# A hybrid attention and convolution FFN layer in fp32 on eight cores: the FFN groups of the last two blocks reordered, the last weight slots in parts, the final norm computed another way

**Trace summary.** How to read it: one execution, slowest core, us unless ns; L and a number is a source line. 1 busy time by engine, 2 the same in 40 slices (tenths; PEclk the granted TensorE clock), 3 DMA queues, 4 the chain that set the end, 5 groups by cost and what they waited for, 6 DMA issues and landing times.

```text
span 648.6 us, 6783 instructions; the slowest of 8 cores (640.9 to 648.6 us)
## 1 busy us (share of the span) xinstructions
PE 594.9 (92%) x2566; PEld 376.8 (58%) x2566; DVE 430.2 (66%) x496; ACT 369.1 (57%) x425; POOL 69.2 (11%) x51
## 2 busy tenths in 40 slices
PE   8899999999998999999999989898988888978883
PEld 6788744469996664546464736464644536354462
DVE  3996659878779696566566565663737548273784
ACT  5653375677788675365565555553617446272674
POOL 0771000000003001101000010101010101001012
PEclk9999999989999999999998989998998998989898
DMA  7965699899999999999999999999999999999961
GB/s 240 340 230 184 214 321 347 287 294 332 331 303 330 326 305 320 341 342 339 348 339 334 342 345 342 345 327 340 345 345 344 337 331 346 344 347 338 336 221 35
DMA packets 29504, 201.97 MB, mean 311 GB/s; under 512 B 3326, under 2 KB 3710, under 8 KB 5790
## 3 DMA queue, kind: packets, MB, share of 16 engines
q1 hardware_dynamic: 29216, 200.21, 91.6%
q0 software_dynamic: 176, 1.07, 0.7%
q10 hardware_dynamic: 80, 0.26, 0.2%
HBM read 201.00 MB, written 0.52 MB: 311 GB/s over the span
## 4 chain that ended last, share of the span: by engine, by line
PE 58%; DMA 22%; DVE 8%; ACT 5%; issue 4%; POOL 1%; SPq 1%; POOLq 0%; ACTq 0%; DVEq 0%
DMA raw_own<-ws 17%; PE ps L1495 16%; PE ps L1385 8%; PE ps L1386 8%; PE ps L1387 8%; PE ps L1513 6%; DMA raw_turned<-ws 5%; PE ps L1505 4%; PE ps L1395 3%; DVE low_own L975 2%; ACT whi_extra L691 1%; DVE conv L1261 1%; ACT whi L691 1%; PE ps L1432 1%; ACT conv L855 1%
## 5 line engine op out<-in xcount | busy, mean ns | idle before, releaser
L975 DVE TENSOR_TENSOR low_own<-raw_own,whi 128x1024 fp32r<-128x1024 f32 (+2 forms) x76 | 117.4, 1558 | 82.8 <-ACT whi L691 82.4
L691 ACT ACTIVATE whi<-raw_own 128x1024 fp32r<-128x1024 f32 (+2 forms) x76 | 98.0, 1301 | 72.3 <-DMA raw_own<-ws 31.8
L1495 PE MATMUL ps<-raw_own,query_rows 128*66 128x512 f32 x160 | 73.2, 604 | 0.0
L643 POOL TENSOR_TENSOR silu<-silu,rstd_bcast 128x256 f32<-128x256 f32 x11 | 22.7, 2061 | 342.2 <-ACT silu L862 342.2
L1495 PEld LDWEIGHTS ps<-raw_own,query_rows 128*66 128x66 f32 x160 | 22.4, 143 | 41.2 <-issue 40.2
L1513 PE MATMUL ps<-whi,hiddenT 128*128 128x512 f32 x88 | 40.1, 455 | 5.6 <-DVE hiddenT L1278 5.6
L1385 PE MATMUL ps<-uT_hi,whi 128*128 128x512 f32 (+1 forms) x96 | 34.2, 357 | 3.8 <-DVE low_own L975 3.8
L1505 PE MATMUL ps<-whi,ub 128*128 128x512 f32 x88 | 36.4, 414 | 0.1
L1387 PE MATMUL ps<-uT_lo,whi 128*128 128x512 f32 (+1 forms) x96 | 33.9, 353 | 0.0
L1513 PE MATMUL ps<-low_own,hiddenT 128*128 128x512 f32 x80 | 33.0, 412 | 0.0
L1505 PE MATMUL ps<-whi_last,ub 128*128 128x512 f32 x44 | 19.9, 453 | 14.2 <-DVE low_late L975 3.6
(11 more groups left out here) (376 smaller groups left out, 1502.2 us busy)
## 6 DMA issues: line engine op xcount, KB each, us to landing
raw_own<-ws SPq DMA_DIRECT2D x86, 1024.0 KB, 20.1
raw_late<-ws SPq DMA_DIRECT2D x18, 1024.0 KB, 29.1
raw_decay<-ws SPq DMA_DIRECT2D x10, 1024.0 KB, 23.0
raw_sums<-ws SPq DMA_DIRECT2D x10, 1024.0 KB, 27.2
raw_scored<-ws SPq DMA_DIRECT2D x10, 1024.0 KB, 27.3
raw_keys<-ws SPq DMA_DIRECT2D x9, 1024.0 KB, 26.7
raw_gated<-ws SPq DMA_DIRECT2D x9, 1024.0 KB, 27.4
raw_mixed<-ws SPq DMA_DIRECT2D x8, 1024.0 KB, 31.8
```

Of the source, the lines that this page charges most:

```text
L643: pool.tensor_tensor(sg[:, :, :], sg[:, :, :], rB2[:, 0:OWN].rearrange("p (o t) -> p o t", o=1) .broadcast_to([P, 4, OWN]), ALU.mult).then ...
L691: act.activation(piece(whi, p), piece(raw, p), ACT.Copy).then_inc(hi_done, 1)
L975: dve.tensor_tensor(piece(low, p), piece(raw, p), piece(whi, p).bitcast(F32), ALU.subtract).then_inc(lo_done, 1)
L1495: ins = pe.matmul(ps[0][0:Q, :], uf[:, kt, :], unsplit(w, c), start=first, stop=last, skip_group_check=True)
```

**Starting point.**

- measured, median of 3 runs: 654.76 us (653.96 to 654.78)
- profiled execution, slowest core (core 5), first to last instruction: 648.6 us
- the other seven cores in it: 640.9 to 645.0 us
- TensorE, VectorE, ScalarE, GpSimd busy: 92%, 66%, 57%, 11%
- DMA engines from 560 to 600 us: busy share 1.00, 344 GB/s
- bytes read from HBM by that core: 201.00 MB, 311 GB/s over the span
- granted TensorE clock, mean of that core: 0.974

**Computes.**

```python
D_MODEL, SEQ, D_FF, CONV_WIDTH = 2048, 512, 5632, 3      # all float32, one layer

def reference(x, ...):
    h = x
    u = rms_norm(h, attn_norm)
    gq, gk, gv, gg, ga, sq, sk, sv = split_cols(u @ w_in)          # w_in: 2048 x 4368
    o_gla = gla_group(gq, gk, gv, gg, ga, w_a_up, b_a_up, gla_norm)
    o_swa = swa_sink_group(sq, sk, sv, sinks, positions)
    h = h + concatenate([o_gla, o_swa], axis=-1) @ w_out           # 2048 x 2048
    h = h + conv_ffn(rms_norm(h, ffn_norm), w_gate, w_up, conv_w, conv_b, w_down)
    return rms_norm(h, final_norm)

def conv_ffn(x, w_gate, w_up, conv_w, conv_b, w_down):             # 2048 x 5632, twice, and 5632 x 2048
    gte = x @ w_gate
    gp = pad(gte, CONV_WIDTH - 1 rows of zeros ahead)
    conv = conv_b
    for tap in range(CONV_WIDTH):
        conv = conv + conv_w[tap] * gp[:, tap:tap + S]
    h = silu(conv) * (x @ w_up)
    return h @ w_down

def rms_norm(x, g):
    return x * rsqrt(mean(x * x, axis=-1, keepdims=True) + 1e-6) * g
```

**Patch.**

1. The order of the groups: the gate and up groups of blocks 9 and 10 come one after the other, and the down groups of blocks 8, 9 and 10 follow them. The split hidden values (`hT`) get a third buffer and a place of their own.
2. The loads of the last three slots come in parts with semaphores of their own: slot `LAST + 1` in halves, `LAST + 2` and `LAST + 3` (`W_FINE` on) in four tiles each, and these two are also split tile by tile. The last tile of all (`PLAIN`) isn't split but multiplied in fp32 with the unsplit hidden values. Ring buffer `turned` is given up from block 5 on, and `mixed` ten slots ahead of the last group. From `LAST - 8` on the splits are issued 2 pieces ahead, and 4 in the last group.
3. The last slot's columns are summed in rows 0 to 63 alone, with three products for each tile, and the low rows of these columns, which are complete one slot group earlier, are added by a matmul with the identity (`add_low_rows`). The low rows and the sums of the other column groups are taken out between the last slots.
4. The gain of the final norm isn't loaded as a broadcast of 0.52 MB. It comes with the parameters as columns (16 more) and is spread by four matmuls of ones with a diagonal, in the up groups of blocks 5 to 8.
5. The last 512 columns stay in PSUM: the square and the gain are taken from there. The output is scaled and stored as 768 and 1280 columns in place of 1024 and 1024.

```diff
 FFN = [("gate", 0), ("up", 0)]
-for _b in range(1, FB - 1):
+for _b in range(1, FB - 2):
     FFN += [("gate", _b), ("down", _b - 1), ("up", _b)]
-FFN += [("gate", FB - 1), ("up", FB - 1), ("down", FB - 2), ("down", FB - 1)]
+FFN += [(_kind, _b) for _b in (FB - 2, FB - 1) for _kind in ("gate", "up")] + [("down", _b) for _b in range(FB - 3, FB)]
 NSLOT = W_FFN + 4 * len(FFN)
...
 HALF = QC // 2
+W_FINE = LAST + 2
 PIECES = [(w, c, n) for w in range(NSLOT)
-          for n in ((1,) if w == 0 else (HALF,) if w < W_WHOLE or w >= LAST else (QC,)) for c in range(0, QC, n)]
+          for n in ((1,) if w == 0 or w >= W_FINE else (HALF,) if w < W_WHOLE or w >= LAST else (QC,)) for c in range(0, QC, n)]
 PIECE_AT = {(w, c): p for p, (w, c, _) in enumerate(PIECES)}
 PIECE_TO = {(w, c + n - 1): p for p, (w, c, n) in enumerate(PIECES)}
-PARTS = [[(0, 1), (1, 1), (2, 2)], [(0, 2), (2, 2)]]
+PARTS = {0: [(0, 1), (1, 1), (2, 2)], 1: [(0, 2), (2, 2)], LAST + 1: [(0, 2), (2, 2)],
+         **{w: [(c, 1) for c in range(QC)] for w in range(W_FINE, NSLOT)}}
+X_PARTS = 2
...
-AHEAD, AHEAD_WHOLE = 8, 4
+AHEAD, AHEAD_WHOLE, AHEAD_LAST = 8, 4, 2
 def first_at(q):
-    return max(FREE_AFTER[q], FRONT - 2, q - (AHEAD_WHOLE if upto(W_FFN) <= q < upto(LAST) else AHEAD))
+    if q >= upto(LAST - 8):
+        return max(FREE_AFTER[q], q - (AHEAD_LAST if q < upto(LAST) else 2 * AHEAD_LAST))
+    return max(FREE_AFTER[q], FRONT - 2, q - (AHEAD_WHOLE if q >= upto(W_FFN) else AHEAD))
...
 HOLDS["late1"] = W_LATE + 1, NSLOT
 HOLDS["keys"] = W_KEYS, NSLOT
 HOLDS["gated"] = W_GATED, NSLOT
-HOLDS["mixed"] = W_MIXED, NSLOT - 4
-HOLDS["turned"] = W_TURNED, NSLOT - 8
+HOLDS["mixed"] = W_MIXED, LAST - 10
+HOLDS["turned"] = W_TURNED, W_FFN + 4 * FFN.index(("gate", FB - 6)) - 8
 RING, _filled = [], {}
 for _d, (_kind, _n) in enumerate(LOADS):
...
 S_MAX, S_EXP = ((136, 141), (169, 171)), ((142, 149), (171, 172))
 S_MIXS = (177, 199)
-def build(nc, xw, xt, xq_in, pos, wsm, ws, wa_in, wau_in, par_in, cst_in, final_norm, out):
...
+    hT, _ = place("hiddenT", [P, HT, 4, 2 * OWN], F32R)
...
             to = raw[RING[d]]
-            if kind == "x" and n < 2:
+            if kind == "x" and n < X_PARTS:
                 load_part(to, xw[n], n, 0, x_part[n][0])
                 if n == 0:
                     sp.dma_start(par[:, :], par_in).then_inc(par_loaded, 16)
-            elif n < 2:
+            elif n > W_FFN and n in PARTS:
+                for i in range(len(PARTS[n])):
+                    load_part(to, ws[n - 8], n, i, w_part[n][i])
+            elif n < X_PARTS:
                 load_part(to, ws[n], n, 0, w_part[n][0])
                 for i in range(1, len(PARTS[n])):
...
                 sp.dma_start(to[:, :], ws[n - 4 * (n >= W_SM) - 4 * (n >= W_GV)]).then_inc(raw_loaded[RING[d]], 16)
-        sp.wait_ge(y_dve, 2)
-        sp.dma_start(out[:, 2 * NW:], xq[0:OWN, 2 * NW:]).then_inc(stored, 16)
+        sp.wait_ge(y_dve, 1)
+        sp.dma_start(out[:, HEAD:], ysh[:, HEAD:]).then_inc(stored, 16)
         sp.wait_ge(stored, 16)
...
             if s == 4 * W_FFN + 8:
                 pool.wait_ge(ms2_ready, 1)
                 pool.tensor_tensor(rstd2[:, :], ms2[:, :], mhalf[0:Q, 0:1], ALU.pow).then_inc(rstd2_ready, 1)
-            if s == 4 * (NSLOT - 8):
-                slots_used(pool, NSLOT - 8)
-                pool.dma_start(fgain[:, :], final_norm.partition_broadcast(OWN)).then_inc(fgain_loaded, 16)
-        pool.wait_ge(fgain_loaded, 16)
         for n in range(3):
+            pool.wait_ge(fg_out, n + 1)
             pool.wait_ge(y_sum, n + 1)
             pool.tensor_tensor(ysh[:, NW * n:NW * n + NW], xq[0:OWN, NW * n:NW * n + NW], fgain[:, NW * n:NW * n + NW], ALU.mult).then_inc(y_gain, 1)
...
         def hidden_hi(b):
             act.wait_ge(hid_ready, b + 1)
-            act.activation(hT[:, b % 2, :, 0:OWN], hid[:, :, :], ACT.Copy).then_inc(hid_hi, 1)
+            act.activation(hT[:, b % HT, :, 0:OWN], hid[:, :, :], ACT.Copy).then_inc(hid_hi, 1)
+        def final_gain(n):
+            act.wait_ge(fg_done, n + 1)
+            act.activation(fgain[:, NW * n:NW * n + NW], ps[0][0:OWN, :], ACT.Copy).then_inc(fg_out, 1)
+        def y_low_rows(n):
+            act.activation(ysh[:, NW * n:NW * n + NW], ps[4 + n][OWN:2 * OWN, :], ACT.Copy).then_inc(y_low, 1)
         def y_square(n):
...
                 split_hi(q)
+            if c == 2 and w >= W_FFN:
+                (kind, b), j, _ = ffn_at(w)
+                if kind == "up" and j == 2 and b in GAIN_BLOCKS:
+                    final_gain(GAIN_BLOCKS.index(b))
+            if s == 4 * LAST + 2:
+                slots_used(act, LAST)
+                y_low_rows(3)
+            for n in range(2):
+                if s == 4 * (LAST + 1 + n) + 2:
+                    slots_used(act, LAST + 1 + n)
+                    y_low_rows(n)
             if s == 4 * W_SM + 2:
...
                         conv_silu(b)
-        for n in range(4):
-            slots_used(act, NSLOT - 3 + n)
-            if n == 0:
-                act.wait_ge(mix_turned, 4)
-            act.activation(ysh[:, NW * n:NW * n + NW], ps[4 + n][OWN:2 * OWN, :], ACT.Copy).then_inc(y_low, 1)
-            if n:
-                y_square(n - 1)
-        y_square(3)
+        slots_used(act, LAST + 3)
+        y_low_rows(2)
+        for n in range(3):
+            y_square(n)
+        slots_used(act, NSLOT)
+        act.wait_ge(y_sq, 3)
+        act.activation(junk[0:OWN, :], ps[7][0:OWN, :], ACT.Square, accum_out=ss3[:, 3:4]).then_inc(y_sq, 1)
         act.wait_ge(rstd3_ready, 1)
-        act.wait_ge(y_gain, 2)
-        for n in range(2):
-            act.activation(xq[0:OWN, NW * n:NW * n + NW], ysh[:, NW * n:NW * n + NW], ACT.Copy, scale=rstd3[:, 0:1]).then_inc(y_act, 1)
-        act.wait_ge(y_act, 2)
-        act.dma_start(out[:, 0:2 * NW], xq[0:OWN, 0:2 * NW]).then_inc(stored_act, 16)
+        act.wait_ge(y_gain, 4)
+        act.activation(ysh[:, 0:HEAD], ysh[:, 0:HEAD], ACT.Copy, scale=rstd3[:, 0:1]).then_inc(y_act, 1)
+        act.wait_ge(y_act, 1)
+        act.dma_start(out[:, 0:HEAD], ysh[:, 0:HEAD]).then_inc(stored_act, 16)
         act.wait_ge(stored_act, 16)
...
+        def final_diag(n):
+            if n:
+                dve.wait_ge(fg_done, n)
+            for f in range(4):
+                col = R_FIN + 4 * n + f
+                ins = dve.tensor_scalar(fdiag[:, P * f:P * f + P], ident, par[:, col:col + 1], None, ALU.mult)
+            ins.then_inc(fg_diag, 1)
         def hidden(b):
             dve.wait_ge(up_turned, b + 1)
...
+            dve.wait_ge(y_low, n + 2)
+            dve.tensor_tensor(xq[0:OWN, col], ysh[:, col], ps[4 + n][0:OWN, :], ALU.add).then_inc(y_sum, 1)
         angles()
...
                 if kind == "up" and j == 2:
                     hidden_lo(b)
+            if c == 2 and w >= W_FFN:
+                (kind, b), j, _ = ffn_at(w)
+                if kind == "down" and j == 0 and b + 1 in GAIN_BLOCKS:
+                    final_diag(GAIN_BLOCKS.index(b + 1))
             for q in splits_at(s):
                 split_lo(q)
+            for n in range(2):
+                if s == 4 * (LAST + 1 + n) + 3:
+                    y_add(n)
             if s == S_STAT:
                 window_stats()
...
-        for n in range(4):
-            col = slice(NW * n, NW * n + NW)
-            dve.wait_ge(y_low, n + 1)
-            dve.tensor_tensor(xq[0:OWN, col], ysh[:, col], ps[4 + n][0:OWN, :], ALU.add).then_inc(y_sum, 1)
+        y_add(2)
+        dve.wait_ge(y_sq, 3)
+        step(dve.tensor_reduce(pre3[:, :], ss3[:, 0:3], AX.X, ALU.add))
+        step(dve.tensor_scalar(pre3[:, :], pre3[:, :], 1.0 / DM, EPS, ALU.mult, ALU.add))
+        slots_used(dve, NSLOT)
         dve.wait_ge(y_sq, 4)
-        step(dve.tensor_reduce(ms3[:, :], ss3[:, :], AX.X, ALU.add))
-        dve.tensor_scalar(ms3[:, :], ms3[:, :], 1.0 / DM, EPS, ALU.mult, ALU.add).then_inc(ms3_ready, 1)
+        dve.scalar_tensor_tensor(out=ms3[:, :], in0=ss3[:, 3:4], scalar=1.0 / DM, in1=pre3[:, :], op0=ALU.mult, op1=ALU.add).then_inc(ms3_ready, 1)
+        dve.wait_ge(fg_out, 4)
+        dve.tensor_tensor(ysh[:, 3 * NW:], ps[7][0:OWN, :], fgain[:, 3 * NW:], ALU.mult).then_inc(y_gain, 1)
         dve.wait_ge(rstd3_ready, 1)
-        dve.wait_ge(fgain_loaded, 16)
-        dve.wait_ge(y_gain, 3)
-        dve.tensor_scalar(xq[0:OWN, 2 * NW:3 * NW], ysh[:, 2 * NW:3 * NW], rstd3[:, 0:1], None, ALU.mult).then_inc(y_dve, 1)
-        dve.scalar_tensor_tensor(out=xq[0:OWN, 3 * NW:], in0=xq[0:OWN, 3 * NW:], scalar=rstd3[:, 0:1], in1=fgain[:, 3 * NW:],
-                                 op0=ALU.mult, op1=ALU.mult).then_inc(y_dve, 1)
+        dve.wait_ge(y_gain, 4)
+        dve.tensor_scalar(ysh[:, HEAD:], ysh[:, HEAD:], rstd3[:, 0:1], None, ALU.mult).then_inc(y_dve, 1)
     @block.tensor
...
+                elif (w, c) == PLAIN:
+                    wait_part(pe, w, c)
...
                             pe.wait_ge(h2_ready, 4)
```

(94 more changed lines are left out.)

2 lines of the change are left out of this document (removed).

**Predicted.** It took the weight bytes to bound the kernel, with the last load and its tail setting the end. Gains of 5.7 (tail) + 1.0 (broadcast) - 0.5 (smaller pieces, queued splits) = 6.2 us gave 648.6 us, range 646.0 to 651.6.

**Outcome.** Faster: a run takes 0.56% less time than it did.

The changed kernel takes 650.16 us (median of 4 runs, 648.52 to 650.45) against 654.36 us for the kernel before (median of 4 runs, 653.09 to 654.78): a ratio of 0.9944, 95% interval 0.9923 to 0.9965. That is 4.2 us, where the prediction had 6.2 us. So the two profiles can be compared in their tails, but not in when their streams end. Executions in which the cores of a die were disturbed are left out of every comparison.

What follows compares the result with a forecast made beforehand.

Steps and rivals of the forecast that it cites:

- The order moves work that the stream hides: Weight stream, 560 to 620 us: new group order and third hidden buffer move only hidden work; no separate gain counted.
- After the last load one fp32 matmul of 0.6 us, then the epilogue: Tail: last tile waits for one matmul, then square, power, scaling, store; 9.0 us with handovers, removing 5.7 us.
- the epilogue: Work after the last matmul: square 0.63 us, power 0.57, scaling about 1.3, store 4.6, plus some 1.3 for engine handovers.
- Seven tile splits behind the last landing: Last slots: parts land bunched, up to seven tile splits queue; with four-fold smaller pieces a cost of 0.5 us together.
- 1.0 us for the broadcast: Last weight loads: dropping the gain's 0.52 MB broadcast, worth 1.5 us at 344 GB/s, counted as 1.0 us gained.
- 0.5 us for the pieces: Last slots: cost of four-fold smaller pieces and bunched landings with queued tile splits, 0.5 us together.
- The time on the other side, 656.8 us: Slower case near the end: two slots' lost stream, 6 us, and small transfers 2 us longer; slower, chance 0.04.
- What I named as the danger: Near the end: ring two buffers smaller runs the DMA queue dry during three back-to-back down-group splits, losing 6 us.

**Why the prediction was right on the side and too large in size.**

**The cause of the 4.2 us.** The main cause is a shorter tail behind the weight stream, and two edits are shown to carry it: the new order of the groups and the last slots in parts. From the last weight packet to the end it took 15.4 us before and 12.1 us on the die with the better clock after; a second profile of the changed kernel on another chip, at a clock of 0.98, showed 12.8 us. On that chip the mean span of the eight cores fell from 650.3 to 646.1 us, by 4.2 us, of which this tail makes 2.6. With the order of the groups alone put back it was 1.7 us longer, and 1.9 us on another chip; with the last three slots loaded and split as before, 1.5 us; with some of the final sums moved back behind the last slots, 0.9 us, which isn't clear of the noise of 1.1 us. In the slowest core's time the old order cost 2.8 us (654.8 against 652.0 us), and its ratio to the kernel before was 0.9986, interval 0.9958 to 1.0014; but in the mean over the cores it kept 2.5 us of the gain, so the order doesn't carry all of it.

**What the tail doesn't explain.** About 1.6 us of the 4.2 (4.2 - 2.6) must lie ahead of the last packet, that is, in a stream that ends earlier. This is an estimate, since the 15.4 us come from a profile on another occasion. The kernels with the old order and with whole last loads give the same: they are 2.5 and 2.7 us shorter than the kernel before, and their tails only 1.2 and 0.7 us. None of them loads the gain of the final norm as a broadcast, and 1.3 to 2.0 us fit its 0.52 MB (1.5 us at 344 GB/s); but they share the smaller ring and the other edits too, so this cause isn't shown.

**"The order moves work that the stream hides" was wrong.** In the old order the low part of the hidden values of block 10 is made among the last splits. The trace of the run with the old order shows it: values ready at 622.4 us, then two slots of splits ahead of the subtraction in VectorE's queue, the subtraction done at 627.25 us, and only then the last group's products, with 10.1 us of TensorE and 7.2 us of epilogue behind them. In the kernel before this wait was there too (core 5, idle time in brackets), yet hidden behind the last load's landing at 633.93 us:

```profile
629.61 0.47 PE L1513 MATMUL ps<-whi,hiddenT 128*128 128x512 f32 x1 [1.67 <-DVE hiddenT L1278]
```

Once the tail behind the last load is cut, it becomes the bound. I judged the order by the old bound. The Trainium skill, "PSUM — Partial Sum Buffer", section "Engine vs sequencer instructions", calls the queues of ScalarE, VectorE and GpSimd strictly first in, first out; by that rule, a short operation waits for the long ones issued before it, and the trace agrees with 4.5 us of splits between the 0.42 us product and the 0.41 us subtraction.

**"After the last load one fp32 matmul of 0.6 us, then the epilogue" was the step that made the size too large.** I forecast that the tail falls by 5.7 us, from 14.7 to 9.0 us; it fell by 2.6 us, from 15.4 to 12.8 us, counted from the last packet. The epilogue was read rightly, even a little long: 8.4 us of the 9.0, where it took 7.2 us from TensorE's last product to the end (9.9 us before). But when the last packet had landed, TensorE still had 4.9 us of work on core 5 and 7.6 us on core 3, and not one matmul. It ran without a pause from the split of the fifth slot from the end (619.72 us on core 5) to 631.97 us. That slot was split whole, 1.92 us on ScalarE and 2.30 us on VectorE, before TensorE could begin. The next three slots landed close behind one another (ScalarE began on them at 618.87, 620.78 and 622.68 us, the last two without waiting), faster than TensorE could make up, with 1.0 us of low rows and 1.02 us of an unsplit tile added to its line. The last tile itself took 1.02 us as two matmul instructions, where I had counted one of 0.6 us.

**Seven tile splits behind the last landing were named, and priced too low.** I had allowed for up to seven of them and for the smaller pieces with 0.5 us together. On core 3 it came so: when the last packet had ended at 632.88 us, VectorE began with four tile splits, a sum and three more, 4.9 us from 632.91 to 637.8 us.

**The total is nearer than its terms.** The tail was counted 3.1 us too large, and the rest, 1.0 us for the broadcast less 0.5 us for the pieces, came to 0.5 us where the means over the cores leave about 1.6. The two errors offset each other in part. The time on the other side, 656.8 us, is 0.2 us more than its own terms, 648.6 + 6 + 2.

**What the fine parts are worth.** With the last loads whole again the tail was 14.5 to 14.9 us, against 12.8, and the mean span 1.5 us longer; the median of the slowest core was only 0.5 us longer, within its noise. So the order and the parts are worth about the same, and each less than the 5.7 us that I had put on the last load alone.

**What TensorE's backlog is worth.** With 2.9 us of products left out of its last slots the tail fell from 13.0 to 12.3 us, or not at all if two cores at a lower clock are left out, and the median time was 645.2 us against 645.0. VectorE's splits and sums end less than a microsecond ahead of TensorE. The end of the changed kernel is set by two engines that are both full for the last 10 us, and a change for one of them alone brings next to nothing.

**The gain's broadcast, counted at 1.0 us.** The bytes fell from 201.00 to 200.49 MB. In the kernel before the broadcast's packets did run among the last weight packets: from 620 to 640 us of core 5 they took 10.4% of the time of the 16 engines, 2.1 us. The run that put it back met a chip with a clock near 0.89, where TensorE was behind the stream and the changed kernel wasn't run beside it, and shows nothing. The 1.3 to 2.0 us that the tails leave would hold this term, but it is neither confirmed nor refuted by itself.

**What I named as the danger didn't come.** I had feared that the smaller ring of buffers lets the load queue run dry near the end. The DMA engines stayed full: share 0.99 and 338 to 345 GB/s from 560 to 600 us, as before.

**What to carry to other kernels.**

When the work behind the last load is cut, look for what was ready just before it: the next bound can be only a few microseconds away, here a short subtraction queued behind 4.5 us of splits. Before counting a finer last load as a gain, add up what each engine still has in its queue when that load lands; if two engines are full there, both must be relieved. Put the small operations that open the last group far ahead of its bulk work, in the order of the groups if need be. And where the slowest of eight cores is the metric, compare the mean over the cores as well before saying what an edit is worth: here the slowest core put two edits at 2.8 and 0.5 us that the mean, and the tails, put at 1.7 and 1.5 us.

**What the runs showed of the hardware that I had not expected.**

The granted TensorE clock was a matter of the chip and the run, not of the kernel: the changed kernel had 0.922 and 0.956 on the dies of one chip and 0.982 on both of another, where the kernel before, beside it, had 0.970 on the mean of its runs. Where it was low, the records show stretches at 0.8125, up to 272 us of a core's time in the first case, and fewer at 0.5 (the level of 1.2 GHz). The kernel is bound by the weight stream only as long as TensorE keeps up: on core 3, at a mean clock of 0.917, TensorE was busy in all of 560 to 600 us, and the tail was 14.8 us; on core 5, at 0.963, it was busy for 36.0 of these 40 us, and the tail was 12.4 us. On the chip with 0.87 to 0.91 the kernel before took 665 us, and tails grew to 26.9 us in a variant of the changed kernel. The Trainium skill, "TensorE: Matmul & The Clock Gate", states in its note on the peak-current limiter a third state at 13/16 of the clock, into which the whole die goes. The trace agrees with the number, 0.8125, but not with the whole die: in the run with the order put back, cores 2 and 3 stood at it for 107 and 106 us and cores 0 and 1 of the same die not at all, and in every profile with this state the two cores of such a pair have nearly the same share of it. The measurement decides: here the state is held by pairs of cores.

The last weight packet trails the rest. In the second profile of the changed kernel, on core 6, seven eighths of the packets of the last two slots were in by 630.0 us and the last only at 635.5 us; evenly, an eighth took about 1.1 us. The Trainium skill, "DMA: Bandwidth & Descriptors", section "Why a DMA increments its semaphore by 16 and not by 1", says that the engines which share a transfer finish independently, and this spread agrees with it.
